# A hybrid attention and state-space layer: eviction priorities, planner allowances, table units and row copies

## The chip, the cores and the metric

The kernel runs on the 8 cores of one Trainium2 chip. Each core computes one element of the batch (2048 tokens of 2048 channels); the cores exchange nothing. The time is the device time of the slowest core, in microseconds (us).

Engines: TensorE (PE, matmuls; PEld is its weight load), ScalarE (ACT), VectorE (DVE), GpSimd (POOL), SyncE (SP, which only issues DMAs). Matmuls accumulate in 8 PSUM banks of 128 x 512 fp32.

## The reference

```
proj = x @ w_in                              # 2048 -> 10280 columns
q, k, v, f, z_att, z_ssd, xbc, dt = split(proj)
# attention, 8 heads of 128: softmax(q k / sqrt(128) + F[t] - F[s]) v, causal,
#   F = cumsum(log_sigmoid(f + b)); result * silu(z_att)
# state-space (SSD), 32 heads of 64 in 8 groups: xs, B, C = silu(causal_conv4(xbc)),
#   dt = softplus(dt + bias), a_cs = cumsum(dt * A) in chunks of 128,
#   y = (C B^T * exp(a_cs[l] - a_cs[s])) (xs dt) + C state exp(a_cs) + D xs
#   gated by silu(z_ssd), RMS norm over each group of 256 channels
out = layer_norm(2**0.25 * x + concat(att, y) @ w_out)
```

## The kernel before, in words

**Stages.** The work of one core is cut into 8 head groups i (one attention head, four SSD heads) by 4 quarters q of 512 tokens: 32 steps, s = 4 i + q (lines 1028 to 1059). Each step has ten projection units (do_unit, lines 809 to 854): xs0, xs1, B, C (each followed by a convolution), k, q, and four token units tok0 to tok3 that give V and the gates. A unit is 16 matmuls of 512 columns into one of three projection banks (PROJ, banks 0 to 2; unit_fm line 676, unit_tok line 691). In head group 0 there is one more unit per quarter, fdt (prologue_quarter, line 702), for the forget and dt columns. Behind a step's units come its attention (line 860) and its SSD (line 934). At the end stands the output projection with the residual and LayerNorm, 16 tiles of 128 tokens (lines 1116 to 1163).

**What empties a bank.** After a convolution unit, conv (line 767) has ScalarE copy the bank into u (line 776) and a scaled copy into acc (line 777); VectorE adds three taps, ScalarE takes tanh, VectorE finishes. k and q are copied by ScalarE (lines 839, 843). A token unit has ScalarE copy V and take tanh (lines 848, 850) and VectorE multiply two gates out of the bank (lines 851, 853).

**The decay rows.** prologue_quarter computes cumulative sums on 64 partitions (cs) and stores them as rows in DRAM: growd for attention, arowd for SSD (lines 723 to 725). Later loads spread one row over all 128 partitions: gbc once per step for attention (line 866), rowb once per chunk of 128 tokens for SSD (line 958). There is room for 16 copies of each row: copy_rows (line 663) makes 15 more on SyncE's queue with two DMAs. copies (line 671) says whether a head group's loads read the one row (all 128 partitions the same) or the 16 copies (8 partitions each). GpSimd masks rowb (line 960), ScalarE takes four exps into dec (line 964). copy_rows waits for the attention store (line 927) of the step that it is given as gate (line 1059).

**Tables.** From cs and the softplus result, prologue_quarter makes per-token tables (lines 727 to 762): eight fp32 transposes on TensorE into bank PV0, a copy into tokt, two fp32 matmuls into bank PV1, and exps, logs and differences on ScalarE and VectorE. PV0 and PV1 (banks 4 and 5) are also where attention accumulates.

**Transposing loads.** SSD needs xs and B with tokens on partitions. In steps 0 to 3 and 31 TensorE transposes them (line 798); elsewhere a transposing DMA on SyncE's queue loads them into xtok and btok (lines 825, 832).

**The order of the work.** Nobody waits in program order alone: every operation is put into a list with an engine, an assumed duration, the buffers that it reads and writes, and a due time (prio), and schedule (line 129) plans each engine greedily: among the operations that are ready on the engine with the lowest free time, that with the smallest due time goes next. Projection matmuls have due times of 1e6 and more, so TensorE takes them when nothing else is ready. A DMA is ready for its readers when its queue's earlier transfers, its own bytes and 1.6 us are over (lines 188 to 194). Each engine then runs its list in exactly that order, with semaphore waits. A unit's due time t advances by 3.46 us per unit (due, line 1018).

**DMA queues.** SyncE issues rows, rowb, gbc, transposing loads and stores; GpSimd issues the weights (slab) and x.

Of the kernel before, what the change touches and what calls it, by code (L numbers as in the profile page):

```python
# [16 lines left out]
EPS = 1e-5  # L17

ENGS = ("pe", "act", "dve", "pool", "sp")

# [64 lines left out]
class Prog:  # L85
# [43 lines left out]
    def schedule(self):  # L129
        ops = self.ops  # L130
        n = len(ops)
        succ = [[] for _ in range(n)]
        left = [0] * n
        for o in ops:
            left[o.i] = len(o.deps)
            for d in o.deps:
                succ[d].append(o.i)
        free = {e: 0.0 for e in ENGS}
        pend = {e: [] for e in ENGS}
        avail = {e: [] for e in ENGS}  # L140
        dma_free = {"pool": 0.0, "sp": 0.0}

        def release(i):
            o = ops[i]
            t = 0.0
            for d in o.deps:
                p = ops[d]
                f = p.fin
                if p.eng == "pe" and o.eng == "pe" and p.key is None:
                    f = p.start + p.dur  # L150
                    t = max(t, f)
                else:
                    t = max(t, f + 0.12 + self.margin[o.eng])
            push(pend[o.eng], (t, o.prio, i))

        for o in ops:
            if not o.deps:
                release(o.i)
        done = 0
        order = []  # L160
        while done < n:
            best = None
            for e in ENGS:
                pe_, av = pend[e], avail[e]
# [12 lines left out]
            if avail[e]:  # L177
                pr, i = pop(avail[e])
            else:
                t0 = pend[e][0][0]  # L180
                while pend[e] and pend[e][0][0] <= t0 + 1e-9:
                    t, pr, i = pop(pend[e])
                    push(avail[e], (pr, i))
                pr, i = pop(avail[e])
            o = ops[i]
            o.start = s
            free[e] = s + o.dur
            if o.key is not None:
                st = max(s + o.dur, dma_free[o.eng])
                us = o.bytes / (o.rate * 1000.0)  # L190
                if o.eng == "sp" and dma_free["pool"] > st:
                    us += min(3.0 * us + 3.0, dma_free["pool"] - st)
                dma_free[o.eng] = st + us
                o.fin = dma_free[o.eng] + 1.6
            else:
                o.fin = s + o.dur + o.tail
            order.append(i)
            done += 1
            for j in succ[i]:
                left[j] -= 1  # L200
                if left[j] == 0:
                    release(j)
        self.order = sorted(order, key=lambda i: (ops[i].start, i))
        self.end = max(o.fin for o in ops)
        return self.end
# [191 lines left out]
def build_program():  # L397
# [259 lines left out]
    pi = [0]  # L657
# [12 lines left out]

    def copies(i, q):

        return (slice(0, 1), [1, 128, 512], b_row1[q]) if i == 0 else (slice(0, 16), [16, 8, 512], b_row[q])


    def unit_fm(name, q, m, t, first=False):
# [25 lines left out]
    def prologue_quarter(q, t):  # L702
# [13 lines left out]
        if q > 0:  # L716
# [7 lines left out]
                   (arowd[0, 4 * q:4 * q + 4, :, :].rearrange("c p l -> p c l"),  # L724
                    cs[32:64, :].rearrange("p (c l) -> p c l", c=4))], "row%d" % q, [bc], [b_row1[q]], pr, 81920, 30.0)

        lst = []
        for c in range(4):
            lst.append((c, 0, cs))
            lst.append((c, 64, sp_))  # L730
        fns = []
        for (c, o, src) in lst:
            fns.append(lambda e, c=c, o=o, src=src: e.transpose(banks[PV0][:, c * 128 + o:c * 128 + o + 64],
                                                                src[:, c * 128:(c + 1) * 128], idn[0:64, 0:64]))
        p.op("pe", fns, 0.6, [bc, bs, b_idn], [bkb[PV0]], pr, tail=0.2)
        CPY("dve", tokt[:, :, :].rearrange("p a b -> p (a b)"), banks[PV0][:, :], 512, [bkb[PV0]], [b_tokt], pr)
        MMS([(banks[PV1][:, 0:256], idn[:, 128:256], tokt[:, :, 0:64], True, True, 256, True)], [b_tokt, b_idn],
            [bkb[PV1]], pr)
        ae = banks[PV1][:, 0:256].rearrange("p (c w) -> p c w", w=64)
        cs_ = slice(4 * q, 4 * q + 4)  # L740
        bt = b_tab[q]
        at_ = tokt[:, :, 32:64]
        dt_ = tokt[:, :, 96:128]
        CPY("dve", G_tok[:, cs_, :], tokt[:, :, 0:8], 32, [b_tokt], [bt], pr)
        ACT(cd[:, cs_, :], ae[:, :, 32:64], AF.Exp, 128, [bkb[PV1]], [bt], pr)
        if q < 3:
            CPY("dve", gref[:, q + 1, :], ae[:, 3, 0:8], 8, [bkb[PV1]], [b_tab[q + 1]], pr)
        TT("dve", tmp2[:, :, :], ae[:, :, 32:64], at_, ALU.subtract, 128, [bkb[PV1], b_tokt], [b_tmp2], pr)
        ACT(tmp2[:, :, :], tmp2[:, :, :], AF.Exp, 128, [], [b_tmp2], pr)
        TT("dve", dtde[:, cs_, :], tmp2[:, :, :], dt_, ALU.mult, 128, [b_tmp2, b_tokt], [bt], pr)  # L750
        ACT(ea[:, cs_, :], at_, AF.Exp, 128, [b_tokt], [bt], pr)
# [15 lines left out]
    def conv(kind, i, q, bk, t):  # L767

        j = ("xs0", "xs1", "B", "C").index(kind)
        blk = (2 * i, 2 * i + 1, 16 + i, 24 + i)[j]  # L770
        u, bu = U[ui[0] % 3]
        ui[0] += 1
        a, ba = ACC[ci[0] % 3]
        ci[0] += 1
        hal, bh = HAL[j]
        ACT(u[:, 3:515], banks[bk][:, :], AF.Copy, 512, [bkb[bk]], [bu], t)
        ACT(a[:, :], banks[bk][:, :], AF.Identity, 512, [bkb[bk], b_c2], [ba], t, bias=cb2[:, blk:blk + 1],
            scale=cw2[:, blk * 4 + 3:blk * 4 + 4], nptr=2)
        if q == 0:
            MEMSET("pool", u[:, 0:3], 0.0, 3, [bu], t)  # L780
        else:
            CPY("pool", u[:, 0:3], hal[:, 0:3], 3, [bh], [bu], t)
        if q < 3:
            CPY("pool", hal[:, 0:3], u[:, 512:515], 3, [bu], [bh], t + 6)
        for k in (2, 1, 0):
            STT(a[:, :], u[:, k:k + 512], cw2[:, blk * 4 + k:blk * 4 + k + 1], a[:, :], ALU.mult, ALU.add, 512,
                [bu, b_c2], [ba], t + 6, 1)
        ACT(u[:, 0:512], a[:, :], AF.Tanh, 512, [ba], [bu], t + 6)
        return (u, bu), (a, ba)
# [19 lines left out]
    def do_unit(kind, s, i, q, t):  # L809

        r = s % 2
        if kind == "fdt":
            prologue_quarter(q, t)
        elif kind in ("xs0", "xs1", "B", "C"):
            bk = unit_fm((kind, i), q, 128, t)
            th, a = conv(kind, i, q, bk, t + 4)
# [19 lines left out]
        elif kind == "k":  # L836
            bk = unit_fm(("k", i), q, 128, t)
            kt, bk_ = KT[s % 5]
            CPY("act", kt[:, :], banks[bk][:, :], 512, [bkb[bk]], [bk_], t + 4)
        elif kind == "q":  # L840
            bk = unit_fm(("q", i), q, 128, t)
            qt, bq = QT[r]
            ACT(qt[:, :], banks[bk][:, :], AF.Copy, 512, [bkb[bk]], [bq], t + 4, scale=SCALE)
        else:
            tt = int(kind[3:])
            v, bv = VV[s % 5]
            bk = unit_tok(i, q, tt, t)
            CPY("act", v[:, tt, 0:128], banks[bk][:, 0:128], 128, [bkb[bk]], [bv], t + 4)
            tz, btz = TZ[tt % 2]
            ACT(tz[:, :], banks[bk][:, 128:512], AF.Tanh, 384, [bkb[bk]], [btz], t + 4, scale=0.5)  # L850
            STT(GZA[r][0][:, tt, :], tz[:, 0:128], 1.0, banks[bk][:, 128:256], ALU.add, ALU.mult, 128,
                [btz, bkb[bk]], [GZA[r][1]], t + 4)
            STT(GZ[r][0][:, tt, :], tz[:, 128:384], 1.0, banks[bk][:, 256:512], ALU.add, ALU.mult, 256,
                [btz, bkb[bk]], [GZ[r][1]], t + 4)

    pbi = [0]
    tbi = [0]
# [160 lines left out]
    def due():  # L1018
# [1 line left out]
        T[0] += UNIT  # L1020
        return t

    first = [("fdt", 0), ("k", 0), ("xs0", 0), ("q", 0), ("xs1", 0), ("k", 1), ("xs0", 1), ("q", 1), ("fdt", 1),
             ("xs1", 1), ("B", 0), ("B", 1), ("C", 0), ("C", 1)]
    first += [("tok%d" % tt, q) for q in (0, 1) for tt in range(4)]
    for n, (kind, q) in enumerate(first):
        do_unit(kind, q, 0, q, due())
    for s in range(32):
        i, q = s // 4, s % 4
        start[s] = T[0] - (4 * UNIT if s == 0 else 0)  # L1030
        if s >= 2:
            kinds = ["k", "xs0", "q", "xs1", "tok0", "B", "tok1", "C", "tok2", "tok3"]
            if i == 0:
                kinds = ["fdt"] + kinds
            elif q == 0:
                kinds = ["k", "xs0", "q", "xs1", "B", "C", "tok0", "tok1", "tok2", "tok3"]
            for kind in kinds:
                t = due()
                do_unit(kind, s, i, q, t)
                if s == 2 and kind in ("k", "xs0", "q", "xs1"):  # L1040
                    x_load(3, ("k", "xs0", "q", "xs1").index(kind), t, [KT[2][1]])
# [13 lines left out]
                slab_load((KORD[9], i + 1), T[0])  # L1055
        attention(s, i, q)
        ssd(s, i, q)
        if i == 0:
            copy_rows(q, T[0] + 40, b_mix_att[0][q])


    base = T[0]
# [123 lines left out]
```

How the kernel before makes its waits and increments, by code:

```python
                def body(e):  # L277
                    for waits, fns, inc, isdma in lists[ename]:
                        for k, v in waits.items():
                            e.wait_ge(sems[k], v)
                        last = len(fns) - 1
                        for j, fn in enumerate(fns):
                            ins = fn(e)
                            if inc is not None and (isdma or j == last):
                                ins.then_inc(sems[inc[0]], inc[1])
                    if ename == "sp":
                        for k, v in finals.items():
                            e.wait_ge(sems[k], v)
```

## Time and profile before

| | us |
|---|---|
| median of 3 runs (1698.3 to 1717.7) | 1702.1 |
| the profiled execution | 1711.3 |
| its span, first to last instruction, on the slowest core (core 1) | 1709.7 |
| TensorE busy in that span | 1644.7 (96%) |
| VectorE, GpSimd, ScalarE busy | 1138.4, 866.2, 857.6 |

The profile is of one execution. Busy TensorE time includes the modelled ends of pipelined matmuls. A wait is named by what released it; "L536" and the like are lines of the kernel, and a helper's line stands for all that use it. The granted clock is a share of full speed: 1.00 is 2.4 GHz, 0.50 is 1.2 GHz.

### The profile page before, as it was taken

Reading aid. Unit: us, or ns where it says so; the run is one execution under the profiler, and the core shown is the slowest. Engines: PE = TensorE matmul, PEld = TensorE weight load, DVE = VectorE, ACT = ScalarE, POOL = GpSimd, SP = SyncE. Lnnn points to the kernel's source line nnn. Section 1 sums busy time; section 2 is a strip of 40 time slices with the busy share of each in tenths; the row PEclk is TensorE's granted clock in tenths of the full one; section 3 lists DMA queues with packets and bytes.
Section 4 is the critical chain, followed back from the end, with each engine's and each line's share of the span. In section 5 each row is a group of like instructions: output and inputs, shape, how many; then the busy total and the mean of one; then the engine's idle time right before and its main releaser. Section 6 shows DMA issues by size and latency. Waiting matters only on the chain.

```text
span 1709.7 us, 31962 instructions; the slowest of 8 cores (1682.9 to 1709.7 us)
## 1 busy us (share of the span) xinstructions
PE 1644.7 (96%) x9108; PEld 803.3 (47%) x9108; DVE 1138.4 (67%) x2341; ACT 857.6 (50%) x1979; POOL 866.2 (51%) x1379
## 2 busy tenths in 40 slices
PE   6999889999999999999999999999899999999997
PEld 2444445554454445544544454454445544444443
DVE  2567657777776887787768677767677665444444
ACT  2767656665566666666665665666566620000000
POOL 3265555655565666565655555556566533222221
PEclk9999989999999999999999999999999999999999
DMA  9976783382248224522642373139465876544421
GB/s 150 152 102 118 120 124 86 78 145 63 56 86 131 63 70 98 116 71 63 123 82 64 75 131 71 54 75 141 98 122 113 185 197 199 138 139 136 135 93 74
DMA packets 180218, 185.30 MB, mean 108 GB/s; under 512 B 118668, under 2 KB 136844, under 8 KB 175820
## 3 DMA queue, kind: packets, MB, share of 16 engines
q1 hardware_dynamic: 162620, 120.07, 29.3%
q0 software_dynamic: 17424, 63.18, 23.3%
q8 instruction: 76, 1.25, 0.3%
q14 instruction: 98, 0.80, 0.2%
HBM read 193.50 MB, written 34.60 MB: 133 GB/s over the span
## 4 chain that ended last, share of the span: by engine, by line
PE 84%; DMA 10%; issue 2%; DVE 1%; ACT 1%; POOL 1%; SPq 0%; DVEq 0%; ACTq 0%; another core or an unknown queue 0%; POOLq 0%
PE bank L536 84%; DMA rowb<-arowd 4%; DMA btok<-BT 3%; DMA xq<-xT 3%; DMA slab<-w_out 1%; DMA xtok<-xsf 0%; ACT L547 0%; DVE acc L569 0%; ACT dec L547 0%; POOL xq L597 0%; POOL slab L597 0%; DVE BT L569 0%; DVE xt L569 0%; DVE xsf L569 0%; SPq L595 0%
## 5 line engine op out<-in xcount | busy, mean ns | idle before, releaser
L536 PE MATMUL bank<-xq,slab 128*128 128x512 bf16 x3072 | 731.8, 381 | 5.3 <-DMA slab<-wpack 2.7
L536 PE MATMUL bank<-slab,xq 128*128 128x512 bf16 x2048 | 482.1, 380 | 0.6 <-DMA slab<-wpack 0.6
L536 PEld LDWEIGHTS bank<-xq,slab 128*128 128x128 bf16 x3072 | 293.3, 98 | 312.5 <-issue 15.2
L569 DVE SCALAR_TENSOR_TENSOR acc<-u,cst,acc 128x512 f32<-128x512 f32 x384 | 317.6, 832 | 40.0 <-ACT acc L547 18.5
L536 PEld LDWEIGHTS bank<-slab,xq 128*128 128x128 bf16 x2048 | 198.3, 98 | 215.0 <-issue 3.2
L547 ACT ACTIVATE dec<-rowb,nb 128x128 bf16<-128x128 f32 x512 | 201.8, 397 | 48.5 <-PE bank L536 26.6
L547 ACT ACT_TABLE_LOAD x18 | 23.1, 1283 | 316.5 <-DVE mv L1135 308.7
L547 ACT ACTIVATE P<-bank,boff 128x512 bf16<-128x512 f32 x192 | 131.2, 683 | 78.0 <-PE bank L536 76.8
L536 PE MATMUL bank<-wo,mTa 128*128 128x512 bf16 x704 | 163.4, 379 | 0.0
L558 POOL TENSOR_TENSOR xdd<-xtok,dtde 128x256 bf16<-128x256 bf16 x120 | 82.9, 693 | 128.7 <-PE bank L536 85.9
L569 DVE SCALAR_TENSOR_TENSOR xt<-xt,bank 128x512 f32<-128x512 f32 x64 | 43.8, 685 | 138.5 <-PE bank L536 138.3
L960 POOL TENSOR_SCALAR_AFFINE_SELECT rowb<-rowb 128x512 f32<-128x512 f32 x128 | 100.0, 781 | 61.7 <-DMA rowb<-arowd 52.8
L536 PE MATMUL bank<-V,P 128*128 128x129 bf16 x1088 | 112.2, 221 | 14.1 <-ACT P L547 7.6
L536 PE MATMUL bank<-slab,mTb 128*128 128x512 bf16 x512 | 121.8, 379 | 1.4 <-DMA slab<-w_out 1.4
L536 PEld LDWEIGHTS bank<-V,P 128*128 128x128 bf16 x1088 | 84.8, 98 | 72.5 <-issue 17.5
L558 POOL TENSOR_TENSOR t<-t,xd 128x256 f32<-128x256 f32 x128 | 103.4, 808 | 22.5 <-DVE t L558 17.3
L558 POOL TENSOR_TENSOR xd<-xtok,cst 128x256 f32<-128x256 bf16 x128 | 90.2, 705 | 46.2 <-ACT xd L547 42.8
L536 PE MATMUL bank<-qT,kT 128*128 128x512 bf16 (+1 forms) x320 | 111.9, 350 | 0.0
L547 ACT ACTIVATE u<-bank 128x512 f32<-128x512 f32 x128 | 75.9, 593 | 67.5 <-PE bank L536 66.5
L536 PEld LDWEIGHTS bank<-wo,mTa 128*128 128x128 bf16 x704 | 68.8, 98 | 81.9
L597 POOL DMA_DIRECT2D slab<-wpack x80 | 47.0, 599 | 110.4 <-PE bank L536 51.4
L569 DVE SCALAR_TENSOR_TENSOR yn<-t,ss,normw 128x256 bf16<-128x256 f32 x128 | 87.0, 680 | 23.1 <-POOL ss L558 19.8
(108 smaller groups left out, 2245.6 us busy)
## 6 DMA issues: line engine op xcount, KB each, us to landing
slab<-wpack POOLq DMA_DIRECT2D x80, 512.0 KB, 7.4
rowb<-arowd SPq DMA_DIRECT2D x128, 256.0 KB, 3.5
xt<-x_tok SPq DMA_DIRECT2D x16, 1024.0 KB, 5.6
out<-xt SPq DMA_DIRECT2D x15, 1024.0 KB, 4.0
xq<-xT POOLq DMA_DIRECT2D x16, 512.0 KB, 26.5
gbc<-growd SPq DMA_DIRECT2D x32, 256.0 KB, 4.1
mixd<-yn SPq DMA_DIRECT2D x128, 64.0 KB, 2.0
slab<-w_out POOLq DMA_DIRECT2D x13, 512.0 KB, 10.4
```

Source lines behind the costliest of these rows:

```text
L536: fns.append(lambda e, o=o, a=a, b=b, s=s, t=t: e.matmul(o, a, b, start=s, stop=t))
L547: return p.op("act", [lambda e: e.activation(out=o, in_=i, func=func, scale=scale, **kw)], dur, reads, writes, prio, tail=0.1)
L558: return p.op(eng, [lambda e: e.tensor_tensor(out=o, in0=a, in1=b, op=op)], dur, reads, writes, prio)
L569: return p.op("dve", [lambda e: e.scalar_tensor_tensor(out=o, in0=a, scalar=s, in1=b, op0=op0, op1=op1)], dve_us(n, nptr) + (0.12 if nptr ...
L597: fns.append(lambda e, o=o, a=a: e.dma_start(out=o, in_=a))
L960: p.op("pool", [lambda e, rb=rb: e.affine_select(v4(rb[:, :]), v4(rb[:, :]), [[0, 4], [1, 128]], ALU.is_ge, fill(e, -1e30), base=0, channe ...
```

## The change

Four edits. The planner counts loads of xtok and btok as 6 us, of rowb and gbc as 3 us later. The due times of what empties a projection bank move from t + 4 to t - 40 (in conv, the argument t is already 4 later, so t - 44 is the same). The tables become a unit of their own, "tab", put four units behind fdt (three for quarter 1), with the same due times computed from the later place, and use two of the projection banks in turn. Head group 1 reads the single row as well, and the copies are made in head group 1.

```
+LATE = {"xtok": 6.0, "btok": 6.0, "rowb": 3.0, "gbc0": 3.0, "gbc1": 3.0}
...
-                o.fin = dma_free[o.eng] + 1.6
+                o.fin = dma_free[o.eng] + 1.6 + LATE.get(o.key[:4], 0.0)
...
     def copies(i, q):
-        return (slice(0, 1), [1, 128, 512], b_row1[q]) if i == 0 else (slice(0, 16), [16, 8, 512], b_row[q])
+        return (slice(0, 1), [1, 128, 512], b_row1[q]) if i < 2 else (slice(0, 16), [16, 8, 512], b_row[q])
...
+    def prologue_tables(q, t):
+        sp_, e_, cs = [x[:, :] for x in tmps]
+        bs, be, bc = b_pt
+        pr = t - 40
+        B1 = PROJ[pi[0] % 3]
+        B2 = PROJ[(pi[0] + 1) % 3]
+        pi[0] += 2
         lst = []
...
-        p.op("pe", fns, 0.6, [bc, bs, b_idn], [bkb[PV0]], pr, tail=0.2)
-        CPY("dve", tokt[:, :, :].rearrange("p a b -> p (a b)"), banks[PV0][:, :], 512, [bkb[PV0]], [b_tokt], pr)
-        MMS([(banks[PV1][:, 0:256], idn[:, 128:256], tokt[:, :, 0:64], True, True, 256, True)], [b_tokt, b_idn],
-            [bkb[PV1]], pr)
+        p.op("pe", fns, 0.6, [bc, bs, b_idn], [bkb[B1]], pr, tail=0.2)
+        CPY("dve", tokt[:, :, :].rearrange("p a b -> p (a b)"), banks[B1][:, :], 512, [bkb[B1]], [b_tokt], pr)
+        MMS([(banks[B2][:, 0:256], idn[:, 128:256], tokt[:, :, 0:64], True, True, 256, True)], [b_tokt, b_idn],
+            [bkb[B2]], pr)
...
-        ACT(u[:, 3:515], banks[bk][:, :], AF.Copy, 512, [bkb[bk]], [bu], t)
-        ACT(a[:, :], banks[bk][:, :], AF.Identity, 512, [bkb[bk], b_c2], [ba], t, bias=cb2[:, blk:blk + 1],
+        ACT(u[:, 3:515], banks[bk][:, :], AF.Copy, 512, [bkb[bk]], [bu], t + -44)
+        ACT(a[:, :], banks[bk][:, :], AF.Identity, 512, [bkb[bk], b_c2], [ba], t + -44, bias=cb2[:, blk:blk + 1],
...
-            CPY("act", kt[:, :], banks[bk][:, :], 512, [bkb[bk]], [bk_], t + 4)
+            CPY("act", kt[:, :], banks[bk][:, :], 512, [bkb[bk]], [bk_], t + -40)
...
-    first = [("fdt", 0), ("k", 0), ("xs0", 0), ("q", 0), ("xs1", 0), ("k", 1), ("xs0", 1), ("q", 1), ("fdt", 1),
-             ("xs1", 1), ("B", 0), ("B", 1), ("C", 0), ("C", 1)]
+    first = [("fdt", 0), ("k", 0), ("xs0", 0), ("q", 0), ("xs1", 0), ("tab", 0), ("k", 1), ("xs0", 1), ("q", 1),
+             ("fdt", 1), ("xs1", 1), ("B", 0), ("B", 1), ("tab", 1), ("C", 0), ("C", 1)]
...
-        do_unit(kind, q, 0, q, due())
+        do_unit(kind, q, 0, q, due() if kind != "tab" else T[0])
...
-                kinds = ["fdt"] + kinds
+                kinds = ["fdt"] + kinds[:4] + ["tab"] + kinds[4:]
...
-        if i == 0:
-            copy_rows(q, T[0] + 40, b_mix_att[0][q])
+        if i == 1:
+            copy_rows(q, T[0] + 40, b_mix_att[1][q])
```

The copies of q and of V, the tanh and the two gate products of a token unit (lines 843, 848, 850, 851, 853) go from t + 4 to t + -40 in the same way; a "tab" takes no due time of its own.

## Rows read from the trace of the kernel before

**Rows 1.** Span and mean granted clock by core.
```profile
core 1: 1709.7 us, clock 0.991
...
core 7: 1682.9 us, clock 0.995
```

**Rows 2.** Core 1 by window: stretch, us, busy by engine, clock, DMA share, GB/s.
```profile
1400.00:1450.00 50.00, 50.00 (x234) 22.68 (x232) 27.14 (x28) 0.00 (x0) 16.57 (x5) 1.00 0.74 239
```

**Rows 3.** Waits of TensorE, 100 to 250 us: us in total, times, longest us.
```profile
PE bank L536 <- ACT P L547: 7.6, 1, 7.6
PE bank L536 <- POOL P L891: 4.5, 2, 2.9
PE bank L536 <- DVE carry L558: 2.8, 1, 2.8
```

**Rows 4.** The same, 250 to 1350 us.
```profile
PE bank L536 <- DMA btok<-BT: 14.5, 5, 5.8
PE bank L536 <- ACT V L574: 1.9, 2, 0.9
```

**Rows 5.** SyncE's timeline, from 150 and 205 us: start us, us, what.
```profile
153.00 0.60 SPq L597 DMA_DIRECT2D arowd<-arowd  x1
...
210.02 0.60 SPq L597 DMA_DIRECT2D arowd<-arowd  x1
214.49 8.96 SPq L597 DMA_DIRECT2D rowb<-arowd  x3
```

**Rows 6.** DMA issues, 205 to 240 us: count, KB each, median us to landing.
```profile
arowd<-arowd SPq DMA_DIRECT2D x1, 960.0 KB, 25.6
rowb<-arowd SPq DMA_DIRECT2D x3, 256.0 KB, 23.1
```

**Rows 7.** Timeline of GpSimd, ScalarE and TensorE, 229 to 247 us, [idle before].
```profile
237.73 0.63 POOL L960 TENSOR_SCALAR_AFFINE_SELECT rowb<-rowb 128x512 f32<-128x512 f32 x1 [11.69 <-DMA rowb<-arowd]
...
238.46 0.90 ACT L547 ACTIVATE dec<-rowb,nb 128x128 bf16<-128x128 f32 x2 [10.87 <-POOL rowb L960]
...
240.56 0.59 PE L536 MATMUL bank<-V,P 128*128 128x129 bf16 x4 [7.62 <-ACT P L547]
```

**Rows 8.** DMA issues, 410 to 500 us.
```profile
rowb<-arowd SPq DMA_DIRECT2D x9, 256.0 KB, 3.2
```

**Rows 9.** Windows around the 7.6 us wait of TensorE.
```profile
235.40:240.60 5.20, 0.04 (x1) 0.07 (x2) 1.04 (x2) 2.05 (x6) 2.87 (x5) 0.50 0.28 58
240.60:245.60 5.00, 5.00 (x19) 2.23 (x20) 3.96 (x7) 4.32 (x12) 4.86 (x9) 0.50 0.32 85
```

**Rows 10.** DMA issues, 93 to 94 us.
```profile
rowb<-arowd SPq DMA_DIRECT2D x1, 256.0 KB, 10.0
```

**Rows 11.** DMA issues, 282 to 286 us.
```profile
arowd<-arowd SPq DMA_DIRECT2D x1, 960.0 KB, 9.4
```

**Rows 12.** SyncE's timeline, 362 to 394 us.
```profile
365.00 0.39 SPq L597 DMA_DIRECT2D mixd<-att  x1
```

**Rows 13.** DMA issues, 359 to 380 us.
```profile
slab<-wpack POOLq DMA_DIRECT2D x5, 512.0 KB, 7.0
```

**Rows 14.** Loads into btok, all of the run.
```profile
DMA to landing us min/median/max: 2.4/2.5/12.2
```

**Rows 15.** Windows after two of the btok waits.
```profile
388.90:392.50 3.60, 3.60 (x14) 1.69 (x15) 1.18 (x3) 1.17 (x3) 2.58 (x4) 0.53 0.00 0
...
1201.60:1204.80 3.20, 3.20 (x16) 1.67 (x17) 0.91 (x3) 1.22 (x4) 1.22 (x2) 0.51 0.99 200
```

**Rows 16.** The page's groups: count, busy us, mean ns, idle before and releaser.
```profile
L547 ACT ACTIVATE P<-bank,boff 128x512 bf16<-128x512 f32 x192 | 131.2, 683 | 78.0 <-PE bank L536 76.8
...
L547 ACT ACTIVATE u<-bank 128x512 f32<-128x512 f32 x128 | 75.9, 593 | 67.5 <-PE bank L536 66.5
```

**Rows 17.** Timeline of TensorE and VectorE, 196 to 213 us.
```profile
198.29 0.71 PE L733 MATMUL bank<-idn,ptmp 64*128 64x64 f32 x8
...
205.02 0.28 DVE L558 TENSOR_TENSOR tmp<-bank,tokt 128x128 f32<-128x128 f32 x1
```

More of the change, by code:

```diff
@@ L732, in prologue_quarter @@
         for (c, o, src) in lst:
-            fns.append(lambda e, c=c, o=o, src=src: e.transpose(banks[PV0][:, c * 128 + o:c * 128 + o + 64],
+            fns.append(lambda e, c=c, o=o, src=src: e.transpose(banks[B1][:, c * 128 + o:c * 128 + o + 64],
                                                                 src[:, c * 128:(c + 1) * 128], idn[0:64, 0:64]))
-        p.op("pe", fns, 0.6, [bc, bs, b_idn], [bkb[PV0]], pr, tail=0.2)
-        CPY("dve", tokt[:, :, :].rearrange("p a b -> p (a b)"), banks[PV0][:, :], 512, [bkb[PV0]], [b_tokt], pr)
-        MMS([(banks[PV1][:, 0:256], idn[:, 128:256], tokt[:, :, 0:64], True, True, 256, True)], [b_tokt, b_idn],
-            [bkb[PV1]], pr)
-        ae = banks[PV1][:, 0:256].rearrange("p (c w) -> p c w", w=64)
+        p.op("pe", fns, 0.6, [bc, bs, b_idn], [bkb[B1]], pr, tail=0.2)
+        CPY("dve", tokt[:, :, :].rearrange("p a b -> p (a b)"), banks[B1][:, :], 512, [bkb[B1]], [b_tokt], pr)
+        MMS([(banks[B2][:, 0:256], idn[:, 128:256], tokt[:, :, 0:64], True, True, 256, True)], [b_tokt, b_idn],
+            [bkb[B2]], pr)
+        ae = banks[B2][:, 0:256].rearrange("p (c w) -> p c w", w=64)
         cs_ = slice(4 * q, 4 * q + 4)
@@ L744, in prologue_quarter @@
         CPY("dve", G_tok[:, cs_, :], tokt[:, :, 0:8], 32, [b_tokt], [bt], pr)
-        ACT(cd[:, cs_, :], ae[:, :, 32:64], AF.Exp, 128, [bkb[PV1]], [bt], pr)
+        ACT(cd[:, cs_, :], ae[:, :, 32:64], AF.Exp, 128, [bkb[B2]], [bt], pr)
         if q < 3:
-            CPY("dve", gref[:, q + 1, :], ae[:, 3, 0:8], 8, [bkb[PV1]], [b_tab[q + 1]], pr)
-        TT("dve", tmp2[:, :, :], ae[:, :, 32:64], at_, ALU.subtract, 128, [bkb[PV1], b_tokt], [b_tmp2], pr)
+            CPY("dve", gref[:, q + 1, :], ae[:, 3, 0:8], 8, [bkb[B2]], [b_tab[q + 1]], pr)
+        TT("dve", tmp2[:, :, :], ae[:, :, 32:64], at_, ALU.subtract, 128, [bkb[B2], b_tokt], [b_tmp2], pr)
         ACT(tmp2[:, :, :], tmp2[:, :, :], AF.Exp, 128, [], [b_tmp2], pr)
@@ L813, in do_unit @@
             prologue_quarter(q, t)
+        elif kind == "tab":
+            prologue_tables(q, t)
         elif kind in ("xs0", "xs1", "B", "C"):
@@ L842, in do_unit @@
             qt, bq = QT[r]
-            ACT(qt[:, :], banks[bk][:, :], AF.Copy, 512, [bkb[bk]], [bq], t + 4, scale=SCALE)
+            ACT(qt[:, :], banks[bk][:, :], AF.Copy, 512, [bkb[bk]], [bq], t + -40, scale=SCALE)
         else:
@@ L847, in do_unit @@
             bk = unit_tok(i, q, tt, t)
-            CPY("act", v[:, tt, 0:128], banks[bk][:, 0:128], 128, [bkb[bk]], [bv], t + 4)
+            CPY("act", v[:, tt, 0:128], banks[bk][:, 0:128], 128, [bkb[bk]], [bv], t + -40)
             tz, btz = TZ[tt % 2]
-            ACT(tz[:, :], banks[bk][:, 128:512], AF.Tanh, 384, [bkb[bk]], [btz], t + 4, scale=0.5)
+            ACT(tz[:, :], banks[bk][:, 128:512], AF.Tanh, 384, [bkb[bk]], [btz], t + -40, scale=0.5)
             STT(GZA[r][0][:, tt, :], tz[:, 0:128], 1.0, banks[bk][:, 128:256], ALU.add, ALU.mult, 128,
-                [btz, bkb[bk]], [GZA[r][1]], t + 4)
+                [btz, bkb[bk]], [GZA[r][1]], t + -40)
             STT(GZ[r][0][:, tt, :], tz[:, 128:384], 1.0, banks[bk][:, 256:512], ALU.add, ALU.mult, 256,
-                [btz, bkb[bk]], [GZ[r][1]], t + 4)
+                [btz, bkb[bk]], [GZ[r][1]], t + -40)
     pbi = [0]
@@ L1037, in build_program @@
             for kind in kinds:
-                t = due()
+                t = due() if kind != "tab" else T[0]
                 do_unit(kind, s, i, q, t)
```

## Prediction, made before the changed kernel was run

> **What bounds the kernel now.** I read four views in this order: the cores, the windows, the waits of TensorE, and for each long wait the timeline and the DMA landings around it. The cores differ: the slowest took 1709.7 us, the fastest 1682.9 us, on the same program [rows 1]. The windows show why TensorE is the bound: from 250 us on most stretches of 50 us have PE busy for all of it. In the out-projection 234 matmuls of 512 columns start in 50.00 us, 0.214 us each, with PE busy for 50.00 us [rows 2]. There is no work to remove in this change; it can only win what TensorE spends waiting, and the clock that it loses by waiting. On core 1 the waits between 100 and 250 us are 7.6 us for an exp on ScalarE, 4.5 us in two waits for GpSimd's mask, and 2.8 us for VectorE's carry, 14.9 us together [rows 3]. From 250 to 1350 us there are five waits for a transposing load of B (btok), 14.5 us with 5.8 us as the longest, and two for the copy of V on ScalarE, 1.9 us [rows 4]. The remaining idle time lies before 100 us and behind the last matmul, where the first loads and the last row's normalisation set the pace; the change leaves both alone.
>
> Behind the 7.6 us the reader is to see one chain. SyncE issues the 960 KB copy of the decay rows at 210.02 us and three rowb loads from 214.49 us on [rows 5]. The copy lands after 25.6 us, at 235.6 us, the rowb loads (median) after 23.1 us [rows 6]; the first can be used at 237.7 us. GpSimd's mask of that rowb sat idle 11.69 us for it, ScalarE's exp of the decay 10.87 us for the mask, and TensorE 7.62 us for the attention exp that stands behind the decay's on ScalarE [rows 7]. In a quiet stretch a rowb load lands in 3.2 us [rows 8], so 20 us of the 23 are the queue.
>
> **The change, part by part.** Sums are made on the profiled execution: 1711.3 us, 1.6 us more than core 1's span.
>
> *Single-copy rows twice.* For head group 1 the loads of rowb and gbc read the one stored row too, and the four pairs of copies are issued behind the attention stores of steps 4 to 7, no longer of steps 0 to 3. So no copy stands before a load on SyncE's queue while group 0 runs. The chain above then loses its first link: 7.6 us. The carry wait of 2.8 us, at 173 us, has the same origin: another such copy was issued at 153.00 us on the same queue [rows 5], and GpSimd then waited for a rowb load behind it. The clock: in 235.4 to 240.6 us TensorE did next to nothing (0.04 us busy) at a granted clock of 0.50, the 1.2 GHz level, and in the 5.0 us after the wait it worked at that level [rows 9]; half of 5.0 us, 2.5 us, was lost. Together -12.9 us, bounds -12.9 and 0 (if the single-row loads are late by themselves); I take all of it, since what their own bursts cost is counted with the allowance below.
>
> (The Trainium skill, TensorE: Matmul & The Clock Gate, Terms, prices a throttled stretch at its length times one minus the granted share. By that, 10.2 us at 0.50 cost 5.1 us, where the rows show only 2.5 us, since the engine had nothing to do in the first half; by the page the sum below would be 2.6 us lower.)
>
> Added are slower loads: 16 rowb and 4 gbc loads of steps 4 to 7 now have all 128 partitions read one row. In group 0 such a load, with another of its kind ahead of it on the queue, landed in 10.0 us [rows 10] against 3.2 us. The due times issue a rowb load 10 us ahead of its mask (t - 14 against t - 4), and 3 us more are now allowed for, so this should hide; it costs where other loads stand beside it. Bounds 0 and 11.2 us (a wait of 2.8 us in each of four steps); I take +1 us.
>
> Moved are the copies, four times one of growd and one of arowd, on SyncE's queue past everything of steps 1 to 4 and in front of rowb, xtok and btok loads of steps 5 to 8. Alone a copy landed in 9.4 us, with no wait of TensorE following [rows 11]. Beside weight loads it took the 25.6 us. The third copy would come behind the attention store at 365.00 us [rows 12], and between 359 and 380 us five weight slabs are loaded [rows 13]. Bounds 0 and 12.9 us (the old stall, whole, in the new place); these slabs landed in 7.0 us, less crowded than the 23 us around 214 us, so I take a third, +4 us.
>
> *Allowance for late loads.* The planner makes what needs xtok or btok 6 us later, and what needs rowb or gbc 3 us later. Nothing is issued earlier; what changes is the order on each engine, so that TensorE has projection matmuls in front of the instruction that needs the load. The btok loads land in 2.5 us as a rule and in 12.2 us at worst [rows 14]; no wait for them exceeds 5.8 us, so 6 us cover each. After three of the five waits the clock fell as well: 388.9 to 392.5 and 1201.6 to 1204.8 us are the first and the last of these stretches, 3.4 us each at about 0.5 with PE busy throughout [rows 15], half of it lost: 3 x 1.7 = 5.1 us. 14.5 + 5.1 = 19.6 us. One of the five waits (at 389 us) falls where the third copy will be, so I take four fifths, -15.7 us; bounds -19.6 and 0. The two waits for the mask, 4.5 us with 2.9 us as the longest, follow from rowb loads in a burst, and the 3 us exceed both: -4.5 us, bounds -4.5 and 0. What hides the allowance is projection work; if that runs out, the 6 us show as a wait at the same place, no worse than now. Nothing is late next at these places but GpSimd's xdd, which needs xtok and gets the same 6 us.
>
> *Bank-emptying first.* The instructions that empty a projection bank (128 pairs of u and acc, 32 each of kT and qT, 128 sets of V, tz and the two gates) get due times 44 us earlier, so on ScalarE and VectorE they pass whatever is ready with them. None is added. What TensorE waits for among them is V, 1.9 us, which goes. Queued behind them now stand exps of P and of the decay: one u takes 0.593 us, one exp of P 0.683 us [rows 16]. Projection matmuls cover that. If the cover is gone, two such evictions ahead of the last exp of each of 32 steps cost 32 x 1.2 = 38 us. Bounds -1.9 and +38; I take -1.9, since it is ScalarE that waits for TensorE before these exps, 76.8 us over the run [rows 16].
>
> *Tables as own unit.* The same eight transposes, two fp32 matmuls and table instructions run, four times, later in the order and in two of the three projection banks; the attention banks become free of them. The last table round held its banks from 198.29 us (transposes) to 205.30 us (the subtract that reads the second bank) [rows 17], 7.0 us. The third projection bank covers one unit of 16 x 0.214 = 3.4 us, so at most 3.6 us each are exposed, 14 us for four. The attention gains banks but TensorE was busy during that round anyway, so no gain below 0. I take 0: the first of the two banks is free after the copy, and attention matmuls now fill the rest.
>
> Sum: -12.9 - 4.5 - 15.7 - 1.9 + 0 + 1 + 4 = -30.0 us, 1711.3 - 30.0 = 1681.3 us. The profiled execution was 9.2 us above the median of the runs shown, 1702.1 us, because its slowest core had the most btok waits; those go, and with them the spread between cores, so I carry 1681 us over unchanged: 1.2% below the median.
>
> **Rivals.** *The stall moves with the copies.* The third copy holds back the transposing loads at 370 to 379 us as it held back rowb: 12.9 instead of 4 us, 1681.3 + 8.9 = 1690 us. For it: the loads landed in the order of issue around 235 us, and five slabs are in flight there. Against it: the planner counts the copy in its order, and 6 us are allowed on top. (The Trainium skill, DMA: Bandwidth & Descriptors, Queues, rings and completion order, says that an engine consumes the descriptors of a ring in ring order; the trace agrees, with rowb landing 2 us behind the copy. By that rule alone this rival is the result.)
>
> *The allowances reach nothing.* The loads come later by as much as the neighbours in the queue, or the consumers wait for something else: the 15.7 and 4.5 us stay, 1701 us, no change. For it: 12.2 us at worst is 9.7 us above the rule, more than 6. Against it: no wait is over 5.8 us.
>
> *Slower: evictions in front of exps.* Place: ScalarE in the last quarter of each head group, where 16 score blocks go through one score bank, each score matmul waiting for the exp of the block before. Price: 38 us and the lost 1.9, so 1681.3 + 39.9 = 1721 us. It decides from the point at which attention falls so far behind that the projection, two steps ahead at most by its buffers, runs out. Against it: no wait of TensorE for an exp after 250 us [rows 4].
>
> **How the numbers follow.** Forecast 0.58, its own range 1672 us (all gains, no cost: 1711.3 - 38.9) to 1691 us (the allowances worth half: 10.1 us less). Copies 0.16, allowances 0.14, slower 0.12. The range for 8 in 10 is 1670 to 1704 us: it takes in the first two rivals and leaves out the slower one. About 1% is what a measurement of this kernel can tell from no change, so faster means below 1685 us: most of the forecast, 0.5, and 0.02 of the copies rival, 0.52; within 1%: 0.36; slower: 0.12.
>
> **What would show it.** Right: no copy issue before 280 us; no wait of TensorE over 3 us between 100 and 250 us and a clock of 1.00 there after the first loads; btok waits under 4 us in all; the V waits gone; the cores within 15 us of each other. For the copies rival: a PE wait on btok or rowb between 365 and 400 us. For the slower one: PE waits on exps of P after 250 us. Wrong altogether would be a new wait, outside these places, of more than 15 us in sum.

## The result, and the profile after

The changed kernel took 1699.1 us in the median against 1706.9 us for the kernel before beside it: ratio 0.9947 with a 95% interval of 0.993 to 0.9965. The medians are of all executions, the ratio and its interval of those in which neither die ran at a lower clock. The forecast was 1681 us, 1.2% faster. The direction was right, but less than half of the gain came. The time lies in the range of 1670 to 1704 us, which says little: no change at all, 1702 us, lies there too. The profiled execution took 1695.4 us, 15.9 us less than the 1711.3 us of the one before, where 30.0 us were forecast.

The cores come first again, the slowest and the fastest:

```profile
core 0: 1679.2 us, clock 0.997
...
core 4: 1693.8 us, clock 0.994
```

They lie 14.6 us apart, before 26.8 us [rows 1]. The mean of the eight spans fell from 1691.2 to 1686.4 us, by 4.8 us only: the slowest core gained three times as much as the cores did on average.

TensorE's waits on core 4 (us in total, times, longest), first from 100 to 250 us, then from 250 to 1350 us:

```profile
PE bank L538 <- DVE oa L560: 8.7, 1, 8.7
PE bank L538 <- DVE dec L560: 1.1, 1, 1.1
...
PE bank L538 <- DVE cb L578: 3.8, 2, 2.0
...
PE bank L538 <- DMA btok<-BT: 0.9, 1, 0.9
```

The waits of [rows 3] for the exp, the mask and the carry are gone, on every core. In their place stands one wait of 8.7 us for VectorE's accumulation of the attention output (oa), some 40 us earlier than the old 7.6 us; on the other cores it is 4.7 to 10.1 us long (on core 2 it stands under cb, 7.8 us). The btok waits of [rows 4] are down to 0.9 us on this core. What holds VectorE is in the timeline of core 4 from 186 us on, VectorE and then TensorE ([idle before <- releaser]):

```profile
188.45 0.41 DVE L571 SCALAR_TENSOR_TENSOR gz<-tz,bank 128x256 bf16<-128x256 f32 x1
200.10 0.48 DVE L571 SCALAR_TENSOR_TENSOR yn<-t,ss,normw 128x256 bf16<-128x256 f32 x1 [11.25 <-DMA mixd<-yn]
200.50 0.42 DVE L560 TENSOR_TENSOR oa<-bank,oa 128x258 f32<-128x258 f32 x1
...
201.07 0.38 PE L538 MATMUL bank<-V,P 128*128 128x129 bf16 x2 [8.67 <-DVE oa L560]
```

VectorE stands still for 11.25 us before it may write yn, the normalised SSD output: yn has two buffers, and the store that reads one of them hasn't landed. The oa that TensorE needs is queued behind it. SyncE's timeline and the DMA landings from 174 us on (count, KB each, median us to landing) say why the store was late:

```profile
172.12 3.29 SPq L599 DMA_DIRECT2D rowb<-arowd  x3
176.57 4.90 SPq L599 DMA_DIRECT2D mixd<-yn  x2
```

```profile
rowb<-arowd SPq DMA_DIRECT2D x2, 256.0 KB, 19.9
slab<-wpack POOLq DMA_DIRECT2D x1, 512.0 KB, 16.3
mixd<-yn SPq DMA_DIRECT2D x1, 64.0 KB, 23.4
```

A store of 64 KB took 23.4 us behind three single-row loads, of which the last two took 19.9 us in the median, beside weight slabs. No copy is near: the first pair goes out at 276.5 us. So the chain of [rows 5 to 7] lost its first link, and another formed behind loads with no copy among them. The clock fell as before (columns as in [rows 9]):

```profile
195.00:201.00 6.00, 0.00 (x0) 0.00 (x0) 0.90 (x3) 0.00 (x0) 1.74 (x3) 0.52 0.89 153
201.00:206.00 5.00, 4.71 (x17) 2.26 (x19) 4.29 (x10) 1.96 (x5) 0.00 (x0) 0.55 1.02 163
```

### The profile page after: what moved, and what is told of

Its sections match the earlier page's. It is cut to its first block, busy times and chain, and to the rows that moved or that the text cites. A ratio compares the mean times of both kernels' runs of the same rounds, so it can differ in the third digit from the quotient of the medians.

```text
span 1693.8 us, 31709 instructions; the slowest of 8 cores (1679.2 to 1693.8 us)
## 1 busy us (share of the span) xinstructions
PE 1629.2 (96%) x8929; PEld 802.1 (47%) x9108; DVE 1133.2 (67%) x2341; ACT 850.2 (50%) x1977; POOL 874.5 (52%) x1379
## 4 chain that ended last, share of the span: by engine, by line
PE 88%; DMA 7%; issue 2%; DVE 1%; POOL 1%; ACT 1%; DVEq 0%; ACTq 0%; POOLq 0%; SPq 0%
PE bank L538 88%; DMA xq<-xT 2%; DMA mixd<-yn 1%; DMA slab<-w_out 1%; DMA btok<-BT 1%; DMA rowb<-arowd 1%; DMA slab<-wpack 1%; DVE acc L571 0%; POOL xq L599 0%; DVE xt L571 0%; POOL slab L599 0%; ACT u L549 0%; DVE T L560 0%; DVE t L560 0%; PE bank L814 0%
## 5 line engine op out<-in xcount | busy, mean ns | idle before, releaser
L538 PE MATMUL bank<-xq,slab 128*128 128x512 bf16 x2996 | 720.4, 380 | 8.6 <-DMA slab<-wpack 2.1
L549 ACT ACTIVATE dec<-rowb,nb 128x128 bf16<-128x128 f32 x512 | 202.5, 397 | 28.8 <-PE bank L538 18.2
L560 POOL TENSOR_TENSOR t<-t,xd 128x256 f32<-128x256 f32 x128 | 107.3, 838 | 42.9 <-DVE t L560 31.4
L972 POOL TENSOR_SCALAR_AFFINE_SELECT rowb<-rowb 128x512 f32<-128x512 f32 x128 | 96.6, 755 | 53.8 <-DMA rowb<-arowd 47.8
L538 PEld LDWEIGHTS bank<-V,P 128*128 128x128 bf16 x1088 | 85.8, 98 | 69.4 <-issue 12.3
L560 POOL TENSOR_TENSOR ss<-ss,cst 128x1 f32<-128x1 f32 x128 | 87.6, 684 | 43.1 <-DVE ss L566 38.1
L560 POOL TENSOR_TENSOR t<-t,gz 128x256 f32<-128x256 f32 x128 | 101.7, 795 | 8.4 <-DVE gz L571 2.3
L571 DVE SCALAR_TENSOR_TENSOR yn<-t,ss,normw 128x256 bf16<-128x256 f32 x128 | 86.2, 674 | 28.4 <-DMA mixd<-yn 12.9
```

What stands on the lines that cost most here:

```text
L538: fns.append(lambda e, o=o, a=a, b=b, s=s, t=t: e.matmul(o, a, b, start=s, stop=t))
L549: return p.op("act", [lambda e: e.activation(out=o, in_=i, func=func, scale=scale, **kw)], dur, reads, writes, prio, tail=0.1)
L560: return p.op(eng, [lambda e: e.tensor_tensor(out=o, in0=a, in1=b, op=op)], dur, reads, writes, prio)
L571: return p.op("dve", [lambda e: e.scalar_tensor_tensor(out=o, in0=a, scalar=s, in1=b, op0=op0, op1=op1)], dve_us(n, nptr) + (0.12 if nptr ...
L972: p.op("pool", [lambda e, rb=rb: e.affine_select(v4(rb[:, :]), v4(rb[:, :]), [[0, 4], [1, 128]], ALU.is_ge, fill(e, -1e30), base=0, channe ...
```

## The experiments

Each kernel was compared with the kernel before on the same chip. Two numbers are given for each from its trace: all waits of TensorE in the waits view, summed and averaged over the eight cores, from 100 to 250 us (early) and from 250 to 1350 us (late). The kernel before has 11.6 early and 6.4 late, the changed one 8.7 and 6.7. All ratios stand in the table at the end. In the waits, T is a block of attention scores with its decay taken off and P its exp; gz and gza are the two gate products that a token unit's bank waits for; xsf, BT and CT are the finished xs, B and C; cb is C B^T, and a wait for VectorE's dec is one for the product of dec and cb; xdd is xs scaled for the state; wpack and w_out are the weights of the projection and of the output projection, which come as slabs.

**A third yn buffer** (`yn3`), the cause of the new wait tried directly.

```
-    YN = ring(2, [128, 256], BF16, "yn")
+    YN = ring(3, [128, 256], BF16, "yn")
...
-            yn, byn = YN[k2]
+            yn, byn = YN[k3]
```

The name of the store's semaphore goes by k3 in the same way.

> The changed kernel with a third buffer for yn (and its own store semaphore). Theory: the new wait of TensorE near 200 us (4.8 to 10.3 us on seven of eight cores) comes from VectorE standing in front of yn until the store two chunks earlier has landed, behind slow single-row loads on SyncE's queue. Then with three buffers the wait for VectorE near 200 us falls below 3 us on most cores, and the time falls by 4 to 8 us, ratio to before 0.990 to 0.993. Rival: the late rowb loads themselves hold TensorE; then a wait of 5 to 10 us stays in the same place under another name (dec or the mask of rowb), and the ratio stays at 0.993 to 0.997.

Ratio 0.9907, early waits 3.7 us. On core 4 these are all that is left of them:

```profile
PE bank L538 <- ACT P L549: 0.9, 1, 0.9
PE bank L538 <- DVE gz L571: 0.4, 1, 0.4
PE bank L538 <- DVE dec L560: 0.4, 1, 0.4
PE bank L538 <- POOL P L903: 0.4, 1, 0.4
```

The new wait is the store's: with the buffer it is gone, and the late rowb loads, the rival, leave no wait of its size. The gain in time is less firm: 0.9907 stands against 0.9947 and, in a second run of the changed kernel, 0.9928, and the intervals touch.

**The change with one part undone** (`no_single`: `if i == 0` in copies and for copy_rows; `no_late`: `+ LATE.get(...)` taken out; `no_tab`: the tables back in fdt with PV0 and PV1; `no_first`: the due times back to t + 4, in conv t).

> The changed kernel with the copies made in head group 0 again and read from head group 1 on. Theory: the copies stand again before rowb loads between 150 and 245 us; a wait of 5 to 9 us near 235 us and one of 1 to 3 us near 173 us come back, beside the new one near 200 us, which has no copy in its queue; time 4 to 8 us above the changed kernel, ratio to before 0.997 to 1.002. Rival: the part only exchanges one stall for another; then the ratio stays at 0.993 to 0.997, the wait near 200 us is smaller by what the one near 235 us is larger.

> The changed kernel with no allowance for late loads. Theory: waits of TensorE for btok come back after 250 us, 4 us per core in the mean and up to 15 us on one, so that the spread between cores and the time of the slowest grow: 4 to 8 us above the changed kernel, ratio to before 0.997 to 1.002. Rival: the allowance gains nothing on the slowest core, whose time is set before 250 us; ratio 0.993 to 0.997.

> The changed kernel with the tables back in the forget and dt unit and in the attention banks. Theory: the unit of its own ends the tables of quarter 3 earlier, which frees the buffers that the weight slabs of slots 10 to 12 take, so that eight weight loads crowd between 164 and 199 us; with the tables back these three go after 205 us as before, the single-row loads of 172 us land in under 15 us, the wait near 200 us falls below 4 us; ratio to before 0.989 to 0.993. Rival: the tables matter through the banks alone; then attention waits for them again and the ratio is 0.995 to 1.000.

> The changed kernel with the due times of what empties a bank back at t + 4. Theory (the allowance pushes instructions later, and TensorE covers that only where banks are emptied early): ratio 1.000 to 1.010, new PE waits of 2 to 6 us each on V, u or acc, 10 us or more in sum between 250 and 1350 us. Rival (emptying first is worth only the V waits of 1.9 us): 0.995 to 0.998, no such waits.

Without the single-copy rows 0.9923, though the copies stand at their old place in head group 0: no wait near 235 us came back, and a shorter one (5.0 us early, up to 6.9 us at a time) stands near 194 us. The theory fell, and so did the rival's wait near 235 us: in the whole change this part isn't what removes the old stall. Without the allowance 1.0041, above the range of the theory: the btok and xtok waits make 14.2 of 17.2 us late. Without the table unit 0.9908, with early waits of 4.5 us. DMA landings from 164 to 199 us on core 4, first in the changed kernel, then without the table unit, then in the kernel before:

```profile
slab<-wpack POOLq DMA_DIRECT2D x8, 512.0 KB, 10.6
...
mixd<-yn SPq DMA_DIRECT2D x3, 64.0 KB, 20.1
```

```profile
slab<-wpack POOLq DMA_DIRECT2D x5, 512.0 KB, 9.9
...
mixd<-yn SPq DMA_DIRECT2D x4, 64.0 KB, 7.2
```

```profile
slab<-wpack POOLq DMA_DIRECT2D x5, 512.0 KB, 7.2
...
mixd<-yn SPq DMA_DIRECT2D x4, 64.0 KB, 6.0
```

One gbc and three single-row rowb loads go out near 171 us in the kernel before as well, so the row loads being together doesn't make the stall by itself. What the table unit adds is weight slabs: three slots share buffers with the tables, the last table exp stands at 186.60 us here against 204.91 us before and 207.48 us without the unit, and on all cores 7 to 9 slabs go out in this stretch, against 5 or 6 without the unit and 4 or 5 before. This agrees with the theory. Slabs alone aren't enough either: `no_single` has the table unit and 5 to 9 slabs here, and its yn stores land in 6 to 10 us. How much the order on SyncE's queue adds wasn't separated.

Without bank-emptying first 1.0105, the slowest of all and just above the theory's range. The waits are on gz (8.7 us per core late) and T (5.6 us), and hardly on V, u or acc, which the theory named (V 0.2 us). The late waits on core 3, the slowest, where xtok is far above its mean of 1.8 us:

```profile
PE bank L538 <- DMA xtok<-xsf: 9.0, 2, 4.7
PE bank L538 <- DVE gz L571: 8.1, 7, 3.7
PE bank L538 <- DVE T L560: 8.0, 5, 5.0
```

**The changed kernel again, and combinations** (`after2`: no edit; `yn3_no_tab`: both edits; `first_late`: `no_single` and `no_tab` together).

> The changed kernel once more, beside the next three. Theory (what the variants before it gained is theirs, not the chip's): ratio to the kernel before 0.993 to 0.997, and the wait of 4 to 10 us near 195 to 202 us on most cores again. Rival (the 0.5% of the first comparison belongs to other executions): ratio under 0.992, as for the variants with a third yn buffer or the tables back.

> The changed kernel with the third yn buffer and with the tables back in fdt, both. Theory (each of the two removes the same wait, a yn store queued behind single-row loads beside crowded weight loads): together they gain no more than one of them, ratio 0.988 to 0.992. Rival (two separate causes, 0.4% each): 0.983 to 0.987.

> Bank-emptying first and the allowance alone: the tables back in fdt, the copies made in group 0 again. Theory (the tables and the single-copy rows gain nothing by themselves; the two that stay carry the gain): ratio 0.988 to 0.993, no wait over 4 us on rowb near 235 us. Rival (the single-copy part is needed to keep the copies off the loads of the first group): 0.995 to 1.000, with a wait of 5 to 8 us near 235 us back on most cores.

The changed kernel gave 0.9928 this time, in line with 0.9947 within the intervals, and its early waits are 8.7 us again, 4.5 us of them on oa and 3.0 us on cb. The third buffer and the tables back gave 0.9873, between the two expectations; the traces speak for one cause: the mean of the cores' spans is 1676.5 us, 1678.0 with the buffer alone, 1677.4 with the tables back alone. Bank-emptying first and the allowance, without the other two parts, give 0.9933, all of the gain of the whole change and just above the theory's range; no exp wait comes back near 235 us, but 4.0 us per core on weight slabs stand early.

**The kernel before with one part alone** (each edit taken from the change by itself).

> The kernel before with the allowance alone. Theory (without early emptying the later instructions pull the gates and evictions behind them, and the projection has no free bank to cover with): ratio 1.003 to 1.012, waits on gz, T or dec of 10 us or more in sum on most cores, btok waits gone. Rival (the allowance gains by itself, as the prediction had it, 20 us less the tenth that it left): 0.988 to 0.996, no such waits.

> The kernel before with bank-emptying first alone. Theory (its worth is that it lets the allowance be covered; alone it takes only the V waits): ratio 0.996 to 1.003, the wait of 5 to 9 us near 235 us still there. Rival 1 (evictions delay exps): over 1.005, PE waits on exps of P or dec after 250 us. Rival 2 (it carries the gain alone): under 0.994.

> The kernel before with the single-copy rows alone. Theory (the copy at 210 us was the first link there): the wait of 5 to 9 us near 235 us gone on all cores, ratio 0.994 to 0.999. Rival (the single-row loads are late by themselves beside the weight slabs): a wait of 4 us or more on P, carry or the mask between 190 and 250 us stays on most cores, ratio 0.999 to 1.004.

> The kernel before with the tables as own unit alone, in two projection banks. Theory (it frees the attention banks but moves the weight loads of the last group-0 step beside the row loads): ratio 0.999 to 1.005, new waits between 180 and 250 us on most cores. Rival (free attention banks are worth it): 0.993 to 0.998.

No part gains alone: 1.0046, 1.0076, 1.0088 and 0.9991; the table unit alone leaves 9.4 us early, on other releasers. The allowance alone does take all btok waits away, but 7.5 us on gz and 4.1 us on T come in their place per core. VectorE and TensorE of core 3:

```profile
1212.84 0.28 DVE L570 SCALAR_TENSOR_TENSOR gza<-tz,bank 128x128 bf16<-128x128 f32 x1
...
1213.41 1.13 DVE L570 SCALAR_TENSOR_TENSOR acc<-u,cst,acc 128x512 f32<-128x512 f32 x1
1214.46 0.68 DVE L570 SCALAR_TENSOR_TENSOR BT<-u,acc 128x512 bf16<-128x512 f32 x1
1215.12 0.79 DVE L570 SCALAR_TENSOR_TENSOR yn<-t,ss,normw 128x256 bf16<-128x256 f32 x1
...
1216.17 0.40 DVE L570 SCALAR_TENSOR_TENSOR gz<-tz,bank 128x256 bf16<-128x256 f32 x1
...
1216.72 1.86 PE L537 MATMUL bank<-slab,xq 128*128 128x512 bf16 x4 [3.49 <-DVE gz L570]
```

The first gate of the bank is read at 1212.84 us, the second, which frees it, only at 1216.17 us, behind an acc, BT and yn that the planner put in front of it; TensorE, which by now should fill the allowance with projection, waits 3.49 us for the bank. That is just what bank-emptying first reorders: with both (`first_late`) no gz wait is left late.

Emptying first alone has the first rival's ratio, but not its waits. It does take the exp wait near 235 us away, against the theory (7.3 us of other waits remain early), but btok waits rise from 3.8 to 11.4 us per core, and exps of P make 0.3 us. Landings of core 3 from 357 to 373 us and the wait of TensorE that follows them, with emptying first alone, then the landings of the kernel before:

```profile
slab<-wpack POOLq DMA_DIRECT2D x5, 512.0 KB, 13.0
...
btok<-BT SPq DMA_TRANSPOSE x1, 15.6
```

```profile
PE bank L536 <- DMA btok<-BT: 9.6, 1, 9.6
```

```profile
slab<-wpack POOLq DMA_DIRECT2D x3, 512.0 KB, 7.1
...
xtok<-xsf SPq DMA_TRANSPOSE x1, 8.0
```

Five weight slabs go out in these 16 us instead of three, and land in 13.0 instead of 7.1 us; the btok load, issued among them, takes 15.6 us. That the slabs come in a burst because the earlier emptied banks let the units end sooner is argued, from this place; the longer landings are shown.

The single-copy rows alone agree with neither expectation in full: they take the early waits from 11.6 to 4.0 us, all of it GpSimd's mask of P and none on exps of P, but late waits go from 6.4 to 18.0 us (btok 5.5, xtok 4.2, gz 3.2). On core 3 (waits from 250 us on, then the landings at 357 to 364 us):

```profile
PE bank L536 <- DMA xtok<-xsf: 8.0, 1, 8.0
```

```profile
arowd<-arowd SPq DMA_DIRECT2D x1, 960.0 KB, 20.3
...
xtok<-xsf SPq DMA_TRANSPOSE x1, 21.7
btok<-BT SPq DMA_TRANSPOSE x1, 19.5
```

**What loses the gain of the single-copy rows, and which allowance counts** (`single_copies0`: on the kernel before, `if i < 2` in copies, the copies still in head group 0; `late_tok` and `late_rows`: the changed kernel with the allowance for xtok and btok, or for rowb and gbc, alone; `yn3_first_late`: `first_late` with the third buffer).

> The kernel before with single-row loads in head group 1 as well, but the copies still made in head group 0. Theory (the moved copies are what loses the gain later on): waits between 100 and 250 us as before, 9 to 13 us per core in the mean, between 250 and 1350 us 5 to 9 us, no xtok wait near 365 to 400 us, ratio 0.999 to 1.004. Rival (the slower loads of head group 1 lose it): 12 us or more per core between 250 and 1350 us, ratio 1.006 to 1.015.

> The changed kernel with the allowance for the transposing loads only. Theory (these 6 us carry the gain of the allowance): ratio 0.992 to 0.998, btok and xtok waits under 2 us per core in the mean. Rival (the 3 us for rowb and gbc carry it): 1.000 to 1.006.

> The changed kernel with the allowance for rowb and gbc only. Theory (the transposing loads are what was late): ratio 1.000 to 1.006, btok and xtok waits of 8 us or more per core in the mean. Rival: 0.992 to 0.998.

> Bank-emptying first, the allowance and a third yn buffer; the tables back in fdt and the copies in head group 0 again. Theory (the single-copy rows pay once the yn store no longer stalls VectorE): ratio 0.990 to 0.995, waits of 5 to 8 us per core between 100 and 250 us, 3 to 5 us of it on weight slabs that stand behind the copy at 208 us. Rival (they are worth nothing there either): 0.985 to 0.989.

With the copies left in head group 0 the late waits are still 12.3 us, 7.1 us of them on xtok; the ratio, 1.0059, is just short of the rival's 1.006. The landings at 350 to 362 us (core 3) hold no copy:

```profile
slab<-wpack POOLq DMA_DIRECT2D x2, 512.0 KB, 18.1
rowb<-arowd SPq DMA_DIRECT2D x1, 256.0 KB, 10.5
mixd<-att SPq DMA_DIRECT2D x1, 128.0 KB, 18.2
...
xtok<-xsf SPq DMA_TRANSPOSE x1, 19.1
```

So the single-row loads hold the transposing loads up by themselves; the copy does the same where it stands there. Neither allowance does it alone: that for xtok and btok gives 0.9986, about half of the way, with new waits on oa (6.0 us) and CT (3.9 us); that for the rows 1.0047, with btok and xtok waits of 9.4 us per core; both together 0.9928 and 0.9947, neither 1.0041. The version without the single-copy rows but with the third buffer gave 0.9896, 0.2% behind the one with them: less than the intervals tell apart. Its waits are the theory's (7.1 us early, 4.8 us of them on weight slabs), its ratio lies between theory and rival. So whether the single-copy rows pay in the best version stays open. Why the allowance for one kind of load makes new waits elsewhere wasn't followed further.

All runs, with the waits per core (us) and the mean of the cores' spans (us); the kernel before has a mean span of 1691.2 us:

| kernel | ratio, 95% interval | early | late | mean span |
|---|---|---|---|---|
| changed | 0.9947, 0.9930 to 0.9965 | 8.7 | 6.7 | 1686.4 |
| after2 | 0.9928, 0.9899 to 0.9957 | 8.7 | 6.1 | 1684.8 |
| first_only | 1.0076, 1.0047 to 1.0104 | 7.3 | 16.3 | 1700.8 |
| late_only | 1.0046, 1.0025 to 1.0067 | 8.3 | 13.4 | 1698.0 |
| single_only | 1.0088, 1.0057 to 1.0119 | 4.0 | 18.0 | 1697.8 |
| tab_only | 0.9991, 0.9964 to 1.0018 | 9.4 | 8.2 | 1690.1 |
| single_copies0 | 1.0059, 1.0021 to 1.0098 | 9.2 | 12.3 | 1694.5 |
| no_first | 1.0105, 1.0064 to 1.0147 | 6.1 | 19.1 | 1707.7 |
| no_late | 1.0041, 1.0010 to 1.0073 | 6.8 | 17.2 | 1700.8 |
| late_tok | 0.9986, 0.9959 to 1.0014 | 7.3 | 14.6 | 1698.0 |
| late_rows | 1.0047, 1.0022 to 1.0072 | 8.9 | 14.7 | 1700.3 |
| no_single | 0.9923, 0.9894 to 0.9951 | 5.0 | 5.1 | 1677.8 |
| no_tab | 0.9908, 0.9882 to 0.9934 | 4.5 | 6.0 | 1677.4 |
| yn3 | 0.9907, 0.9882 to 0.9933 | 3.7 | 6.1 | 1678.0 |
| first_late | 0.9933, 0.9901 to 0.9964 | 7.4 | 4.6 | 1681.3 |
| yn3_no_tab | 0.9873, 0.9836 to 0.9911 | 4.6 | 4.9 | 1676.5 |
| yn3_first_late | 0.9896, 0.9854 to 0.9938 | 7.1 | 4.4 | 1680.4 |

`yn3_no_tab`, 1685.8 us, beats both kernels: on the same chip its undisturbed executions took 1684.0 to 1687.1 us, those of the changed kernel (`after2`) 1692.1 to 1697.4 us. For the other versions under 0.994 the intervals overlap that of `after2`. The waits and the mean span of a kernel come from one execution.

## Why the prediction was right or wrong

Two steps failed: "I take all of it" for the early waits, and "I carry 1681 us over unchanged", with the terms sized on the slowest core. In the traces TensorE's early waits fell by 2.9 us per core and the late ones not at all.

**What bounds the kernel** was right: the kernels with less than the 18.0 us of waits of before (early and late) were faster or the same, those with more slower, but for `late_tok` (21.9 us, 0.9986).

**Single-copy rows**, -12.9 us: here the prediction failed, at "I take all of it". The waits named did go, and the part alone gives 7.6 us per core early, as the chain said. (The mask's 4.5 us went with the allowance, as forecast: none is left early in `late_only`, 4.0 us per core in `single_only`.) But the reason given for leaving nothing out, that the loads' own bursts were counted with the allowance, holds only for those who read rowb. The store behind these loads has no allowance, two buffers, and VectorE's queue behind it. On average 8.7 of 11.6 us of early waits stayed, as other waits: 2.9 us were won. The chain was not the only way to lose the old wait either: no exp wait over 0.2 us is left early in `late_only`, `first_only` or `no_single`, and each has 8.3, 7.3 or 5.0 us of other waits in its place. And "20 us of the 23 are the queue" compared unlike loads: the 3.2 us [rows 8] belong to loads that read 16 copies, while the load that the mask waited for until 237.7 us was the last single-row one of head group 0; two such loads took 19.9 us here with no copy on the queue.

**Moved copies and slower loads**, +4 and +1 us: in the changed kernel about right on core 4, where a third copy (368.5 us) held xtok and btok for 26.4 and 16.3 us and TensorE waited 1.5 us for T. Alone they cost 11.6 us late, 5.8 us of it on btok and xtok: for these the copies rival had the right mechanism, but missed that the loads do it without a copy; with the allowance 0.1 us of btok and xtok waits is left in the changed kernel, without it 14.2 us.

**Allowance**, -15.7 us for btok: the waits went as said, and 0.1 us per core is left. But the late waits in sum stayed (6.4 and 6.7 us per core): 1.4 us on cb, 1.1 us on T and 1.6 us more on slabs of w_out came in place of btok's 3.7 us, and the prediction had no term for them. (Part of the last is the window's edge: from 1250 to 1420 us these slabs cost 3.1 us before and 4.2 us after.) The term was mis-sized: core 1 had 14.5 us of them [rows 4], the cores on average 3.8 us, each of the other seven under 4.8 us in sum. "What hides the allowance is projection work; if that runs out, the 6 us show as a wait at the same place, no worse than now" failed: alone, it runs out for want of an empty bank, at other places, and is worse than before (1.0046).

**Bank-emptying first**, -1.9 us: the V waits fell on average from 0.7 to 0.2 us, and waits for exps of P come to at most 1.8 us on any core between 250 and 1350 us; the slower rival was refuted. But the term was summed by itself. Left out of the change it costs 1.0105 against 0.9928 on the same chip, 1.8% or 30 us, the largest of all parts, while alone it loses 0.8%. Alone, emptying and allowance cost 0.76% and 0.46%; together they gain 0.67%. Neither has a price of its own: the four parts taken alone add up to 2.0% slower, the whole is 0.5 to 0.7% faster.

**Tables**, 0: right alone (0.9991), where TensorE waits for none of the tables' own instructions; but it is a balance, with early waits down by 2.2 us and late ones up by 1.8 us. In the change they seem to cost: without them 0.9908, mean span 1677.4 us against 1686.4 and 1684.8 us, though the intervals overlap that of `after2`. The cost is not by banks, as the bounds had it, but by the slabs that go out earlier beside the row loads. With the third buffer little of it is left (mean spans 1678.0 and 1676.5 us), which speaks for the same stall.

**Carried over to the median.** "I carry 1681 us over unchanged" assumed that what one slow core loses the median loses. The slowest core fell by 15.9 us, the mean of the cores by 4.8 us, the median by 7.8 us.

Of the signs, the btok waits and the spread under 15 us came; the V waits went but for 1.8 us on one core; the first copy, at 276.5 us on core 4, came 3.5 us too soon; no wait over 3 us and a clock of 1.00 before 250 us failed, and showed where to look.

## What to carry to other kernels

Where a slow load is moved or added on a queue, list what is queued behind it, stores included, and ask how many buffers the store's producer has: two were too few here, and a third took the early waits from 8.7 to 3.7 us per core. Price an allowance together with what covers it, by undoing each in the presence of the other. Size a term from all cores, not from the slowest one alone.

## What was unexpected of the hardware

A 64 KB store took 23.4 us and a 128 KB one 18.2 us though nothing of theirs was large: they stood behind 256 KB loads in which all 128 partitions read one row, while 512 KB weight slabs were under way. Both belong to it: before the change the same three loads were there near 171 us (core 4) with five slabs from 164 to 199 us instead of eight, and the yn stores of that stretch landed in 6.0 us in the median instead of 20.1. In order of issue, GpSimd's mask of the third of these loads began at 197.34 us (core 4), released by its landing, and the yn that waited for the store at 200.10 us. (The Trainium skill, DMA: Bandwidth & Descriptors, Queues, rings and completion order, says that an engine takes the descriptors of a ring in ring order; the trace agrees, with 2.8 us between the two.)

After the 8.7 us wait the clock stayed at about half, 0.55, for 5.0 us, with TensorE busy for 4.71 us: 0.45 x 4.71 = 2.1 us more for one wait, as in [rows 9]. In the 6.0 us before it, at 0.52, nothing was lost to the clock, since TensorE had nothing to do.
